# LayerNorm moments of the second token tile: pre-added in fp32 on GpSimd, and the roots of two tiles taken at one place

### Which function is being tuned?

```python
h = rmsnorm(x, norm1_g)
z = h @ w_in                       # za | zg | zp | gate_a | gate_b, 1024 columns each
a = za * sigmoid(zg)
a = causal_dwconv(a, prev_conv, conv_dw)            # width 31, per channel
a = layernorm(a + conv_b, ln_g, ln_b)               # over the 1024 channels
a = silu(a) @ w_conv_out
p = (multiscale_pool(zp) @ w_pool per group) * pool_scale
m = sigmoid(gate_a) * a + sigmoid(gate_b) * p
x = x + m @ w_out
...                                # ConvFFN
def layernorm(x, g, b):
    mu = mean(x, -1); xc = x - mu
    return xc * rsqrt(mean(xc * xc, -1) + EPS) * g + b
```

### Which lines change?

For tile 1 of each group, GpSimd adds up the values and the squares of chunks 0 to 6 in fp32, while the convolution goes on, and writes each sum as bf16 at the last addition. TensorE then needs four matmuls at mix unit 6: the sum and chunk 7, for values and for squares. ScalarE makes the squares of tile 1 right behind the convolution's output, like those of tile 0; a square's buffer of tile 1 comes free when GpSimd has read it. The moments of tiles 0 and 1 are read at hooks 5 and 7 and kept in lnA; both roots are taken at hook 7, the Ln of both before the Exp of both. LN_PLAN now has (moments, root, first hook of the applications, how many per hook). Tile 0 is applied from hook 8 (it was 6), tile 1 from hook 16 (it was 14 in the group of two tiles and 17 in that of three), tile 2 from hook 24 (it was 25).

```diff
-LN_PLAN = {2: ((0, 8, 5, 6, 1), (7, 2, 12, 14, 1)),
-           3: ((0, 8, 5, 6, 1), (7, 1, 16, 17, 1), (18, 2, 23, 25, 2))}
+LN_PLAN = {2: ((5, 7, 8, 1), (7, 7, 16, 1)), 3: ((5, 7, 8, 1), (7, 7, 16, 1), (14, 15, 24, 2))}
+LADD = 7
...
+            def ln_added(t):
+                i = (g, l, t.idx, NCH - 1)
...
+                pe.wait_ge(S["la"], (g, l, t.idx, LADD - 1, 0))
+                nc.tensor.matmul(K.bank[6][:, 0:t.n], lhsT=K.onesD[:, :], rhs=K.lsum[0][:, 0:t.n], start=True, stop=False)
+                nc.tensor.matmul(K.bank[6][:, 0:t.n], lhsT=K.onesD[:, :], rhs=K.cs[:, NCH - 1, t.lo:t.lo + t.n], start=False, stop=True)
...
+                if u == 6:
+                    ln_added(G.tiles[1])
-                for t2 in G.tiles[1:]:
+                for t2 in G.tiles[2:]:
                     for c in range(NCH):
-                        if u == square_hook(G, t2, c) + 1:
+                        if u == square_hook(c) + 1:
                             ln_sum(c, t2)
...
-                square_c(c, t0)
+                for t in G.tiles[:2]:
+                    square_c(c, t)
...
+                roots = [t for t in G.tiles if h == root_hook(G, t)]
+                for t in roots:
+                    A = K.lnA[:, t.lo:t.lo + t.n]
+                    act.wait_ge(S["lvar"], (g, l, t.idx))
+                    nc.scalar.activation(out=A, in_=A, func=AF.Ln, bias=K.epsc[:, 0:1]).then_inc(S["lln"].hit((g, l, t.idx)), 1)
+                for t in roots:
+                    A = K.lnA[:, t.lo:t.lo + t.n]
+                    act.wait_ge(S["lln"], (g, l, t.idx))
+                    nc.scalar.activation(out=A, in_=A, func=AF.Exp, scale=-0.5).then_inc(S["lsd"].hit((g, l, t.idx)), 1)
...
+    def add_ln(g, l, *chunks):
+        G, t = GROUPS[g], GROUPS[g].tiles[1]
+        for c in chunks:
+            i = (g, l, t.idx, c)
...
+            pool.wait_ge(S["cs"], (g, l, c, t.idx))
+            pool.wait_ge(S["lsq"], i)
+            for k, src in enumerate((K.cs[:, c, t.lo:t.lo + t.n], K.sq[sq_slot(K, ("ln",) + i)][:, 0:t.n])):
+                acc = K.f[k][:, 0:t.n]
+                if c == 0:
+                    P_.tensor_copy(out=acc, in_=src).then_inc(S["la"].hit(i + (k,)), 1)
+                    continue
+                pool.wait_ge(S["la"], i[:3] + (c - 1, k))
+                P_.tensor_tensor(out=K.lsum[k][:, 0:t.n] if c == LADD - 1 else acc, in0=acc, in1=src,
+                                 op=ALU.add).then_inc(S["la"].hit(i + (k,)), 1)
...
+        if (kind, q) == ("za", 3):
+            add_ln(g, l, 0)
+        if (kind, q) == ("gb", 3):
+            add_ln(g, l, 1, 2)
+        if (kind, q) == ("wp", 2):
+            add_ln(g, l, 3, 4)
+        if (kind, q) == ("gb", 0):
+            add_ln(g, l, 5, 6)
         load_weight(i)
```

More of the change, by code:

```diff
@@ L98 @@
         "sq sd sga cs zx sgb sgc lsq lm2 lln lsd av ag gl "
-        "rs hn fha fsa sha glu fhz fsz shz lvar lna lu lu2 cso et ps pb pm gat xo mask dcv vt1 vt gt1 gt hw hh am xd yf gam").split()
+        "rs hn fha fsa sha glu fhz fsz shz lvar lna lu lu2 cso et ps pb pm gat xo mask dcv vt1 vt gt1 gt hw hh am xd yf gam la").split()
 class P:
@@ L172, in __init__ @@
             self.spool = one.enter_context(nc.sbuf_tensor("spool", [128, NCH, NSEQ * 15], BF16))
+            self.lsum = [one.enter_context(nc.sbuf_tensor(f"lsum{i}", [128, TW], BF16)) for i in range(2)]
         self.act = sb("act", [128, NF, MAXT])
@@ L333, in down_units, with moments_hook, root_hook, square_hook @@
     return [(d, t) for d in range(n) for t in G.tiles] + [(d, t) for t in G.tiles for d in range(n, NCH)]
-LN_PLAN = {2: ((0, 8, 5, 6, 1), (7, 2, 12, 14, 1)),
-           3: ((0, 8, 5, 6, 1), (7, 1, 16, 17, 1), (18, 2, 23, 25, 2))}
[L343 to L350, removed]
+LN_PLAN = {2: ((5, 7, 8, 1), (7, 7, 16, 1)), 3: ((5, 7, 8, 1), (7, 7, 16, 1), (14, 15, 24, 2))}
+LADD = 7
+def moments_hook(G, t):
+    return LN_PLAN[G.nt][t.idx][0]
+def root_hook(G, t):
+    return LN_PLAN[G.nt][t.idx][1]
+def square_hook(c):
+    return 9 + c // 2
 def applied(G, h):
@@ L356, in applied @@
     for t in G.tiles:
-        first, rate = LN_PLAN[G.nt][t.idx][3:]
+        first, rate = LN_PLAN[G.nt][t.idx][2:]
         n = rate * max(0, h - first + 1)
@@ L493, in ln_sum @@
                 freed[6] = freed[7] = (S["lvar"], (g, l, t.idx))
+            def ln_added(t):
+                i = (g, l, t.idx, NCH - 1)
+                pe.wait_ge(*freed[6])
+                pe.wait_ge(*freed[7])
+                pe.wait_ge(S["cs"], (g, l, NCH - 1, t.idx))
+                pe.wait_ge(S["la"], (g, l, t.idx, LADD - 1, 0))
+                nc.tensor.matmul(K.bank[6][:, 0:t.n], lhsT=K.onesD[:, :], rhs=K.lsum[0][:, 0:t.n], start=True, stop=False)
+                nc.tensor.matmul(K.bank[6][:, 0:t.n], lhsT=K.onesD[:, :], rhs=K.cs[:, NCH - 1, t.lo:t.lo + t.n], start=False, stop=True)
+                pe.wait_ge(S["la"], (g, l, t.idx, LADD - 1, 1))
+                pe.wait_ge(S["lsq"], i)
+                nc.tensor.matmul(K.bank[7][:, 0:t.n], lhsT=K.onesD[:, :], rhs=K.lsum[1][:, 0:t.n], start=True, stop=False)
+                nc.tensor.matmul(K.bank[7][:, 0:t.n], lhsT=K.onesD[:, :], rhs=K.sq[sq_slot(K, ("ln",) + i)][:, 0:t.n],
+                                 start=False, stop=True).then_inc(S["ls"].hit(i), 1)
+                freed[6] = freed[7] = (S["lvar"], (g, l, t.idx))
             for c in range(2, NCH):
@@ L550, in pe_program @@
                 freed[b] = (S["gam"], i)
[L551 to L554, removed]
             for d, t in by_tile(G):
@@ L666, in square @@
         nc.scalar.activation(out=K.sq[i % 3][:, 0:n], in_=src, func=AF.Square).then_inc(S[sig].hit(key[1:] if sig == "lsq" else key), 1)
+        if sig == "lsq" and key[3] == 1 and key[4] < LADD:
+            sqs.append((S["la"], key[1:] + (1,)))
+            return
         sqs.append((S["ls"], key[1:]) if sig == "lsq" else (S["zsq"], key))
@@ L784, in ln_work @@
                 hook[0] += 1
-                for t in G.tiles[1:]:
+                for t in G.tiles[2:]:
                     for c in range(NCH):
-                        if h == square_hook(G, t, c):
+                        if h == square_hook(c):
                             square_c(c, t)
@@ L796, in ln_work @@
                 for t in G.tiles:
-                    i = (g, l, t.idx)
-                    if h == ab_hook(G, t):
-                        act.wait_ge(S["ls"], i + (NCH - 1,))
+                    if h == moments_hook(G, t):
+                        act.wait_ge(S["ls"], (g, l, t.idx, NCH - 1))
                         nc.scalar.activation(out=K.lnB[:, t.lo:t.lo + t.n], in_=K.bank[6][:, 0:t.n], func=AF.Copy)
[L801 to L808, removed]
+                        nc.scalar.activation(out=K.lnA[:, t.lo:t.lo + t.n], in_=K.bank[6][:, 0:t.n],
+                                             func=AF.Square).then_inc(S["lm2"].hit((g, l, t.idx)), 1)
+                roots = [t for t in G.tiles if h == root_hook(G, t)]
[7 more added lines that the diff above has]
+                    nc.scalar.activation(out=A, in_=A, func=AF.Exp, scale=-0.5).then_inc(S["lsd"].hit((g, l, t.idx)), 1)
                 while hook[1] < min(applied(G, h), NCH * G.nt):
@@ L1122, in ln_work @@
                     i = (g, l, t.idx)
-                    if h == ab_hook(G, t):
+                    A, B = K.lnA[:, t.lo:t.lo + t.n], K.lnB[:, t.lo:t.lo + t.n]
+                    if h == moments_hook(G, t):
                         dve.wait_ge(S["lm2"], i)
                         dve.wait_ge(S["ls"], i + (NCH - 1,))
-                        nc.vector.tensor_tensor(out=K.f[0][:, 0:t.n], in0=K.bank[7][:, 0:t.n], in1=K.f[0][:, 0:t.n],
-                                                op=ALU.subtract).then_inc(S["lvar"].hit(i), 1)
-                    if h == ab_hook(G, t) + 1:
+                        nc.vector.tensor_tensor(out=A, in0=K.bank[7][:, 0:t.n], in1=A, op=ALU.subtract).then_inc(S["lvar"].hit(i), 1)
+                for t in G.tiles:
+                    i = (g, l, t.idx)
+                    A, B = K.lnA[:, t.lo:t.lo + t.n], K.lnB[:, t.lo:t.lo + t.n]
+                    if h == root_hook(G, t):
                         dve.wait_ge(S["lsd"], i)
-                        B = K.lnB[:, t.lo:t.lo + t.n]
-                        nc.vector.scalar_tensor_tensor(out=B, in0=B, scalar=-1.0,
-                                                       in1=K.lnA[:, t.lo:t.lo + t.n], op0=ALU.mult,
+                        nc.vector.scalar_tensor_tensor(out=B, in0=B, scalar=-1.0, in1=A, op0=ALU.mult,
                                                        op1=ALU.mult).then_inc(S["lna"].hit(i), 1)
@@ L1296, in gate @@
                          in1=K.gl[K.bk.get(("gl",) + i, 0)][:, 0:t.n], op=ALU.mult).then_inc(S["am"].hit(i), 1)
+    def add_ln(g, l, *chunks):
[3 more added lines that the diff above has]
+            if c == 0:
+                pool.wait_ge(S["hn"], ("n1", g, l, G.end, NCH - 1))
```

(9 more changed lines are left out.)

### Where does the old version spend its time?

The page is one execution under the profiler, slowest core; times in us unless marked ns, Lnnn a source line. Parts: engine busy times, 40 slices in busy tenths (PEclk is TensorE's granted clock), DMA queues, the critical chain, the costliest instruction groups (busy, mean ns, idle before and its releaser), DMA issues.

```text
span 2269.0 us, 39827 instructions; the slowest of 8 cores (2256.7 to 2269.0 us)
## 1 busy us (share of the span) xinstructions
PE 2099.1 (93%) x13440; PEld 1018.8 (45%) x13440; DVE 1267.3 (56%) x2360; ACT 898.3 (40%) x1775; POOL 392.1 (17%) x529
## 2 busy tenths in 40 slices
PE   5898999998998999997798899999979979999996
PEld 2343444443443444433454445555535534455553
DVE  3545477723646487623564548885137455588823
ACT  3235255512234255432235525553123363365511
POOL 1000024410000034400000002443000000044410
PEclk9999999999998999999899999999999999999998
DMA  7743444435652544445885243333376533333334
GB/s 145 177 100 62 75 75 75 73 67 113 153 107 41 84 80 80 80 116 99 190 190 131 66 74 60 72 57 72 73 142 146 132 57 67 57 57 59 71 74 93
DMA packets 82358, 212.06 MB, mean 93 GB/s; under 512 B 16272, under 2 KB 32400, under 8 KB 81808
## 3 DMA queue, kind: packets, MB, share of 16 engines
q0 software_dynamic: 38880, 133.71, 33.7%
q1 hardware_dynamic: 37392, 64.65, 11.1%
q10 hardware_dynamic: 5888, 11.16, 1.6%
HBM read 285.42 MB, written 16.78 MB: 133 GB/s over the span
## 4 chain that ended last, share of the span: by engine, by line
PE 81%; DVE 6%; issue 4%; ACT 4%; DMA 3%; ACTq 1%; DVEq 0%; SPq 0%; POOL 0%; POOLq 0%
PE bank L577 29%; PE bank L419 27%; PE bank L624 14%; PE bank L477 6%; PE bank L441 3%; DMA shift<-aext 2%; PE bank L408 2%; ACT sg L697 1%; ACTq L653 1%; DVE wsum L1148 1%; PE bank L491 1%; DVE sg L1171 1%; DMA xahead<-tokens 1%; DVE f L1148 1%; ACT sq L666 1%
## 5 line engine op out<-in xcount | busy, mean ns | idle before, releaser
L577 PE MATMUL bank<-h,wslot 128*128 128x512 bf16 x2816 | 616.1, 379 | 4.2 <-DVE x L1190 2.7
L419 PE MATMUL bank<-h,wslot 128*128 128x510 bf16 (+1 forms) x2880 | 576.2, 352 | 10.6 <-ACT sg L697 8.0
L577 PEld LDWEIGHTS bank<-h,wslot 128*128 128x128 bf16 x2816 | 271.3, 98 | 327.3 <-issue 6.1
L419 PEld LDWEIGHTS bank<-h,wslot 128*128 128x128 bf16 x2880 | 262.0, 98 | 298.2 <-issue 37.9
L1214 DVE SCALAR_TENSOR_TENSOR accg<-bank,fw,accg 128x510 f32<-128x510 f32 (+1 forms) x440 | 293.7, 668 | 102.4 <-ACT accg L872 101.9
L624 PE MATMUL bank<-act,wslot 128*128 128x510 bf16 (+1 forms) x1760 | 338.0, 349 | 0.0
L1295 POOL TENSOR_TENSOR act<-acc,gl 128x510 bf16<-128x510 f32 (+1 forms) x220 | 246.2, 1119 | 397.6 <-ACT gl L854 351.1
L1214 DVE SCALAR_TENSOR_TENSOR acc<-bank,fw,acc 128x510 f32<-128x510 f32 (+1 forms) x440 | 292.6, 665 | 11.5 <-ACT acc L872 11.0
L697 ACT ACTIVATE sg<-bank 128x510 f32<-128x510 f32 (+1 forms) x240 | 125.4, 531 | 296.3 <-PE bank L419 188.3
L666 ACT ACTIVATE sq<-x 128x510 bf16<-128x510 f32 (+1 forms) x176 | 97.7, 571 | 361.6 <-DVE x L1236 261.1
L624 PEld LDWEIGHTS bank<-act,wslot 128*128 128x128 bf16 x1760 | 160.9, 98 | 160.6 <-issue 1.6
(11 more groups left out here) (93 smaller groups left out, 1607.2 us busy)
## 6 DMA issues: line engine op xcount, KB each, us to landing
wslot<-w_up POOLq DMA_DIRECT2D x88, 512.0 KB, 6.6
wslot<-w_in POOLq DMA_DIRECT2D x80, 512.0 KB, 7.2
shift<-aext SPq DMA_DIRECT2D x240, 105.1 KB, 3.1
wslot<-w_down POOLq DMA_DIRECT2D x32, 512.0 KB, 6.9
shift<-aext SPq DMA_DIRECT2D x240, 65.6 KB, 2.8
wslot<-w_conv_out POOLq DMA_DIRECT2D x16, 512.0 KB, 8.3
wslot<-w_out POOLq DMA_DIRECT2D x16, 512.0 KB, 7.4
wslot<-w_down POOLq DMA_DIRECT2D x16, 384.0 KB, 9.4
```

Of the source, the lines that this page charges most:

```text
L419: ins = nc.tensor.matmul(K.bank[b][:, 0:t.n], lhsT=w[:, kc, 128 * cc:128 * (cc + 1)], rhs=src[:, kc, t.lo:t.lo + t.n], start=(kc == 0), st ...
L577: return nc.tensor.matmul(K.bank[b][:, 0:2 + t.n if one else 10 * NWIN], lhsT=w[:, kc, 128 * cc:128 * (cc + 1)], rhs=rhs, start=(kc == 0), ...
```

### How long did it take before?

| what | value |
|---|---|
| time, median of 3 runs (range) | 2270.41 us (2269.27 to 2272.85) |
| profiled execution, its own time | 2270.02 us |
| its span, slowest of 8 cores | 2269.0 us (2256.7 to 2269.0 us) |
| PE busy | 2099.1 us, 93% |
| DVE busy | 1267.3 us, 56% |
| ACT busy | 898.3 us, 40% |
| POOL busy | 392.1 us, 17% |
| chain that ended last, by engine | PE 81%, DVE 6%, issue 4%, ACT 4%, DMA 3% |
| PE bank L491 on that chain | 1% |
| granted TensorE clock, mean of the slowest core | 0.974 |

### Faster or slower?

The kernel now needs 0.76% less time.

The changed kernel takes 2253.74 us (median of 4 runs, 2253.52 to 2254.91) against 2271.51 us before (4 runs, 2269.27 to 2272.85): a ratio of 0.9924 with a 95% interval of 0.9907 to 0.9941, 17.8 us less. Launches in which four or all eight cores were granted a lower clock took over 2% longer and are left out of every time in this document.

What follows compares the result with a forecast made beforehand. TensorE was taken to bound the kernel, but to wait for ScalarE among the mix and merge units. From 2270.4 us, 1 to 2 us per two-tile pass and 4 to 5 per three-tile pass, about 12 us, gave 2258 us, range 2240 to 2272.

Steps and rivals of the forecast that it cites:

- Among these units TensorE is not the bound: Mix and merge units: TensorE waits for ScalarE, 4.35 us for a square and 4.94 us for a silu.
- The saved matmuls, 10.5 us: Mix units: 12 matmuls fewer in each of four passes, 2.6 us a pass, most of it expected to be given back.
- The waits for squares, 32.8 us: Mix and merge units: TensorE's eight waits for squares, 32.8 us, mostly lose their cause; most expected to be given back.
- Two-tile passes: 1 to 2 us each: Mix and merge: tile 0's silu ends within half a microsecond of before; tile 1's paired applications follow; 1 to 2 us each.
- the loop of two units: Mix units: ScalarE and VectorE's gate, pooled product, two tensor operations and silu take 5.8 us; TensorE needs 4.4 us.
- Three-tile passes: 4 to 5 us each: Mix and merge: 12 us of waits each, tile 0 has slack; a third to a half gained, 4 to 5 us each.
- GpSimd's additions would not reach the end: Convolution: GpSimd's additions lie beside it and should not reach the end; no time was given for them.
- The sum of about 12 us: All four passes: the gains expected in two-tile and three-tile passes together, about 12 us, for 2258 us.

### Why was the prediction right, and where its steps were off?

The main cause of the measured outcome: the change takes the work on tile 1's moments out of the mix units, and it is worth 10.3 of the 14.5 us that the mix and merge units gave (490.2 to 475.7 us over the four passes, means over the cores). That is what they gave when the pre-addition and the early squares were tried alone, with every root and application left where it was. The other 4.2 us are a gain and a loss: taking tile 1's root with tile 0's at unit 7, with the applications from units 8 and 16, gave 13.1 us more (479.9 to 466.8 us), all in the three-tile passes, and the earlier place of tile 2's squares, root and applications took 8.9 us back (466.8 to 475.7).

- *Among these units TensorE is not the bound; it waits for ScalarE.* Only partly so in the kernel before: the chain of work (each step followed back to what released it) from the first pooling map to the first w_conv_out spends 28.3 of 53.7 us on TensorE in a two-tile pass and 42.2 of 67.5 us in a three-tile pass. With the pre-addition alone it is 17.6 and 28.8 us.
- *The saved matmuls, 10.5 us, would mostly not count.* True of the changed kernel: with the 12 matmuls of each pass put back into units 8 to 13, these units took 474.5 us, 1.2 us less than without them; TensorE did them while it would have waited. Put at unit 6, ahead of the moments that ScalarE waits for, the same matmuls cost 9.0 us. It is not shown for the kernel before, and its trace speaks against it: there 4.0 and 4.9 us of a pass's chain were matmuls of moments, 0.9 and 2.2 us with the pre-addition alone, and that alone gave 10.3 us.
- *The waits for squares, 32.8 us, would mostly lose their cause and be given back elsewhere.* Right: they fell to 11.5 us, while waits for the last silu rose from 9.9 to 17.8 us and those for gates from 8.0 to 14.4 us.
- *Two-tile passes: 1 to 2 us each, with tile 0's last silu ending within half a microsecond of where it ended before.* Measured 2.3 us each, but that silu, for which the first w_conv_out waits, came 5.6 us earlier, counted from the first pooling map: 2.0 us by the pre-addition alone, 3.6 us more by taking both roots ahead of the applications. The step took the loop of two units as 5.8 us, from a trace in which tile 1's squares stood in it. Without them it is 4.97 us, and eight squares put back gave 5.80 us again, which made this way 1.3 us longer. The merge, in which four units carry two applications each at 5.9 us a unit, gave 3.3 us back. The two nearly cancel, so that the forecast came near by luck.
- *Three-tile passes: 4 to 5 us each, a third to a half of 12 us of waits.* Measured 5.0 us each (133.3 to 128.3 us), but the share was a guess that hid larger terms, so this too is luck. The pre-addition gave 2.7 us a pass, the new place of the roots and applications of tiles 0 and 1 6.7 us more, and the earlier place of tile 2's, which the prediction did not price at all, took 4.4 us back: a silu of the same unit stands behind the root there, and it is 6.6 us from one unit's gate on ScalarE to the next.
- *GpSimd's additions would not reach the end.* Right as far as the traces show: from the first convolution matmul to the first mix unit a pass takes 86.7 us (two tiles) and 101.7 us (three), 87.0 and 101.8 us before.
- *The sum of about 12 us*, so 2258 us, was 2.5 us short of the 14.5 us in these units. The other 3 us or so of the measured 17.8 us lie outside them, and that part of the time scatters: 1770.4 and 1773.9 us in two traces of the changed kernel, 1775.1 us in that of before. Whether any of it belongs to the change stays open.

How the pre-addition's 10.3 us divide between the matmuls that TensorE no longer makes and the squares that ScalarE no longer makes there stays open. Eight squares a pass, put back into the changed kernel, cost 3 to 4 us, and its matmuls, put back, nothing; but under the old order of roots and applications neither was put back.

### What carries over to other kernels?

Where an engine waits in one stage for a loop of two others, price a change there by that loop, gate to gate in the trace, and not by the work that it takes off the waiting engine: in the mix and merge units of the changed kernel 48 matmuls cost nothing inside the waits and 9 us ahead of the step that starts the loop. But follow the chain first, in the kernel as it stands: the same matmuls may lie on it before the change and not after it, as they did here. Take the loop's time without the instructions that the change removes from it. And try a table switch where no function of the old table is due right behind it: around the same root it was 6.6 us from gate to gate among the applications and 4.0 us at their end, and the kernel with tile 2's work at the later place took 466.8 us in these units, 8.9 us less than the change.

### What did the runs show of the hardware?

VectorE's busy time rose by 19 us with the same instructions, and the trace shows which: those that read SBUF while GpSimd adds, in the stage of the convolution. Of pm<-zext (two SBUF inputs) the mean over the cores went from 0.35 to 0.64 us. By tile, before and after: line, engine, operation, count, then min/median/max in ns.

```profile
L1016 DVE TENSOR_TENSOR pm<-zext x24: 163/420/427, 147.5 to 1795.8; 128x510 bf16<-128x510 bf16 x16, 128x24 bf16<-128x24 bf16 x4, 128x128 bf16<-128x128 bf16 x4
```

```profile
L1044 DVE TENSOR_TENSOR pm<-zext x24: 165/422/2793, 149.9 to 1787.2; 128x510 bf16<-128x510 bf16 x16, 128x24 bf16<-128x24 bf16 x4, 128x128 bf16<-128x128 bf16 x4
```

One of the long ones, timeline of the changed kernel, VectorE and GpSimd:

```profile
151.46 0.43 DVE L1044 TENSOR_TENSOR pm<-zext 128x510 bf16<-128x510 bf16 x1 [0.40 <-ACT zext L750]
...
153.00 2.79 DVE L1044 TENSOR_TENSOR pm<-zext 128x510 bf16<-128x510 bf16 x1 [0.92 <-ACT zext L750]
...
153.29 1.10 POOL L1344 TENSOR_TENSOR f<-f,cs 128x510 f32<-128x510 f32 x1
...
154.34 1.16 POOL L1344 TENSOR_TENSOR f<-f,sq 128x510 f32<-128x510 f32 x1
```

The same subtraction takes 0.43 us alone, and 2.79 us when two additions of GpSimd lie over it; it ends 0.29 us behind the second, though it began 0.29 us ahead of the first. So it was in all 16 cases of this size over the 8 cores (2.79 to 2.80 us each). A copy with one SBUF input was held in the same way: zext<-histz, 128x15, took 0.17 us alone and 2.52 to 2.55 us in the eight cases that began 0.3 us ahead of an addition. Not every instruction is held: wsum<-wsum, 128x522 fp32, with two SBUF inputs, kept its 0.70 us in the 11 cases in which an addition began while it ran. The Trainium skill (SBUF — State Buffer, "Who interferes with whom") says that a VectorE instruction with two SBUF inputs contends with a GpSimd instruction that reads SBUF; the trace agrees, with 2.79 us against 0.43. The convolution stage, in which this happens, did not get longer (86.7 and 101.7 us a pass, 87.0 and 101.8 before).
